# A hybrid Fourier and retention layer on 8 cores: the residual of batch 0 added by VectorE from a second load of x, with plain stores, in place of a DRAM copy and accumulating stores

**Trace summary.** The page is one execution under the profiler, slowest core; times in us unless marked ns, Lnnn a source line. Parts: engine busy times, 40 slices in busy tenths (PEclk is TensorE's granted clock), DMA queues, the critical chain, the costliest instruction groups (busy, mean ns, idle before and its releaser), DMA issues.

```text
span 830.9 us, 13668 instructions; the slowest of 8 cores (821.6 to 830.9 us)
## 1 busy us (share of the span) xinstructions
PE 635.9 (77%) x4272; PEld 364.6 (44%) x4272; DVE 413.4 (50%) x937; ACT 401.9 (48%) x767; POOL 106.1 (13%) x301
## 2 busy tenths in 40 slices
PE   0046755888979876879988898878888768699994
PEld 0033533555545533534444454645545435344442
DVE  0233343475765652521455566676656534313576
ACT  0547542466273651255476756373745511652432
POOL 4000002121212111000012122212121110000000
PEclk9999667999999997989999999999899978999998
DMA  8998007709996008160069987003000071600493
GB/s 125 225 253 223 1 2 95 109 3 172 156 158 98 2 1 123 42 164 2 4 160 216 200 133 100 2 2 102 1 1 2 0 117 43 134 14 1 148 330 156
DMA packets 31315, 79.38 MB, mean 96 GB/s; under 512 B 3846, under 2 KB 14598, under 8 KB 31116
## 3 DMA queue, kind: packets, MB, share of 16 engines
q0 software_dynamic: 15248, 28.88, 23.1%
q1 hardware_dynamic: 15996, 49.62, 22.6%
HBM read 77.99 MB, written 25.17 MB: 124 GB/s over the span
## 4 chain that ended last, share of the span: by engine, by line
PE 53%; ACT 14%; DVE 14%; issue 11%; DMA 6%; SPq 1%; DVEq 1%; ACTq 0%; POOL 0%; POOLq 0%
ACT R L877 13%; PE ps L636 12%; PE ps L706 10%; PE ps L522 7%; PE ps L620 6%; DVE R L1070 5%; DVE R L1062 5%; DMA R<-x 4%; PE ps L643 3%; PE ps L576 2%; DVE R L1066 2%; PE ps L663 2%; PE ps L566 2%; DMA R<-w_in 1%; DVE R L1067 1%
## 5 line engine op out<-in xcount | busy, mean ns | idle before, releaser
L877 ACT ACTIVATE R<-ps 128x384 bf16<-128x384 f32 (+6 forms) x348 | 207.6, 625 | 357.6 <-PE ps L636 108.5
L636 PE MATMUL ps<-R 128*128 128x384 bf16 x1024 | 196.0, 342 | 4.6 <-ACT R L877 4.5
L1062 DVE TENSOR_TENSOR R<-R 128x1024 bf16<-128x1024 bf16 (+4 forms) x212 | 111.8, 566 | 53.4 <-ACT R L877 45.0
L636 PEld LDWEIGHTS ps<-R 128*128 128x128 bf16 x1024 | 100.4, 102 | 67.2 <-issue 17.2
L706 PE MATMUL ps<-R 128*128 128x512 bf16 x512 | 113.3, 379 | 0.0
L486 POOL CAST R<-R 128x128 bf16<-128x128 f32 x240 | 70.4, 293 | 329.8 <-DVE R L1070 329.8
L1070 DVE SCALAR_TENSOR_TENSOR R<-R,ps 128x128 f32<-128x128 f32 x240 | 83.1, 346 | 44.6 <-DVE R L1070 27.1
L877 ACT ACTIVATE R<-R 128x512 bf16<-128x512 bf16 (+7 forms) x164 | 96.5, 625 | 8.4 <-DMA R<-x 4.0
L1062 DVE TENSOR_TENSOR R<-ps,R 128x512 bf16<-128x512 f32 (+2 forms) x82 | 50.7, 634 | 94.3 <-PE ps L551 66.9
L706 PEld LDWEIGHTS ps<-R 128*128 128x128 bf16 x512 | 49.3, 98 | 57.4 <-issue 0.9
L620 PE MATMUL ps<-R 128*128 128x512 bf16 x256 | 71.0, 428 | 0.0
(11 more groups left out here) (70 smaller groups left out, 543.8 us busy)
## 6 DMA issues: line engine op xcount, KB each, us to landing
R<-x SPq DMA_DIRECT2D x48, 512.0 KB, 6.7
out<-R POOLq DMA_DIRECT2D x16, 512.0 KB, 8.2
out<-R SPq DMA_DIRECT2D x16, 512.0 KB, 4.3
R<-w_in POOLq DMA_DIRECT2D x6, 1024.0 KB, 18.4
R<-w_ada POOLq DMA_DIRECT2D x8, 512.0 KB, 20.3
R<-w_out POOLq DMA_DIRECT2D x2, 2048.0 KB, 17.6
R<-R SPq DMA_DIRECT2D x64, 64.0 KB
R<-ctx SPq DMA_DIRECT2D x4, 512.0 KB, 11.6
```

The lines of the kernel that those rows point to most:

```text
L636: ins = e.matmul(ps[t % 2][:, 0:384], M.hT[:, ic, t * 128:(t + 1) * 128], W(ic, 1024 + h * 512, 1408 + h * 512), start=ic == 0, stop=ic == 7)
L877: return e.activation(out=out, in_=in_, func=func, **kw)
L1062: return e.tensor_tensor(out=out, in0=in0, in1=in1, op=op)
```

**Timings so far.**

| what | value |
|---|---|
| median of 3 runs | 834.33 us (832.03 to 836.05) |
| the profiled execution | 832.57 us |
| its span on the slowest core (core 3) | 830.9 us |
| spans of the 8 cores | 821.6 to 830.9 us |
| busy, share of the span: PE, DVE, ACT, POOL | 77%, 50%, 48%, 13% |
| out stage of batch 0 | about 411.5 to 484 us |
| there, in 411 to 447.5 us: PE, DVE, ACT busy; DMA share | 32.94, 19.04, 25.70 of 36.5 us; 0.68 |
| there, in 447.5 to 484 us: PE, DVE, ACT busy; DMA share | 31.09, 23.04, 24.83 of 36.5 us; 0.96 |
| 16 accumulating stores (POOL), 512 KB each, issue to landing | median 8.2 us |
| 16 plain stores of batch 1 (SP), 512 KB each | median 4.3 us |
| 48 loads of x (SP), 512 KB each | median 6.7 us |
| DRAM copy of x, issued at 191.7 us, landed | 59.1 us later |
| HBM read and written by the core | 77.99 MB, 25.17 MB |

**Task.**

```python
shift, scale, gate = adaln_params(c, w_ada, b_ada)
h = modulate(rms_norm(x, g_pre), shift, scale)              # x: (16, 2048, 1024) float32
f_in, f_gate, q, k, v, r_gate = jnp.split(h @ w_in, IN_SPLITS, axis=-1)
...                                                         # rotary, context states
ret = bidirectional_retention(q, k, split_heads(v), decay_logit, st_fwd, st_bwd)
y = concatenate([fourier_branch(f_in, f_gate, w_fourier),
                 gated_retention(ret, r_gate, ret_gn_gain)], axis=-1) @ w_out
return x + gate * rms_norm(y, g_post)
```

**Change tried.** DVE now adds x to batch 0's tiles, from four new SBUF buffers, and SP stores the sums plainly. The eight `y` buffers are split for batch 0 into four for x and four for y. The copy of x in DRAM and the accumulating stores are gone. SP issues the loads and the stores, and the waits at the start of batch 1 follow the new readers of the shared memory.

```diff
--- before.py
+++ after.py
@@ -305,6 +305,7 @@
         self.junk = v16(o + 55808, 1024)
 
         self.y = [v32(o + d, 1024) for d in (2048, 6144, 28672, 32768, 36864, 40960, 45056, 49152)]
+        self.x0, self.y0 = self.y[0:4], self.y[4:8]
         self.xr = [v32(o_WINR + 4096 * i, 1024) for i in range(4)] + [v32(o + d, 1024) for d in (10240, 14336, 18432)]
 
     def take(self, nbytes):
@@ -364,8 +365,6 @@
     q.wait_ge(("xn0", 19))
     dma(out=M.gg_row[0:2, :], in_=M.bgate_d.partition_broadcast(2)).then_inc(s.up("gvec", 0, by=16), 16)
     dma(out=M.gp_row[0:2, :], in_=M.gpost_d.partition_broadcast(2)).then_inc(s.up("gvec", 1, by=16), 16)
-    q.wait_ge(("rgate", 0, 1, 0))
-    dma(out=M.out[0], in_=M.x[0]).then_inc(s.up("xcopy", by=16), 16)
     q.wait_ge(("gg", 1))
     dma(out=M.gg_scr, in_=M.gg_row[0:2, :]).then_inc(s.up("ggw", by=16), 16)
 
@@ -399,8 +398,23 @@
     for r in range(12, 16):
         shuffle(0, r)
     load_GG(0)
-    for t in range(3, NT):
+    for t in range(3, 6):
         load_xb(t)
+
+
+    def load_x0(t):
+        q.wait_ge(("yx", 0, t - 4) if t >= 4 else ("S2", 0, 3, 3))
+        dma(out=M.x0[t % 4], in_=M.x[0, t * 128:(t + 1) * 128, :]).then_inc(s.up("xs%d" % (t % 4), t, by=16), 16)
+
+    for t in range(4):
+        load_x0(t)
+    for t in range(NT):
+        if t + 6 < NT:
+            load_xb(t + 6)
+        q.wait_ge(("yx", 0, t))
+        dma(out=M.out[0, t * 128:(t + 1) * 128, :], in_=M.y0[t % 4]).then_inc(s.up("oy%d" % (t % 4), t, by=16), 16)
+        if t + 4 < NT:
+            load_x0(t + 4)
 
 
     def load_xr(t):
@@ -409,7 +423,7 @@
         elif t < 7:
             q.wait_ge(("out", 1, 3, 0))
         else:
-            q.wait_ge(("yx", t - 7))
+            q.wait_ge(("yx", 1, t - 7))
         dma(out=M.xr[t % 7], in_=M.x[1, t * 128:(t + 1) * 128, :]).then_inc(s.up("xr%d" % (t % 7), t, by=16), 16)
 
     for t in range(4):
@@ -422,12 +436,12 @@
         shuffle(1, r)
     load_GG(1)
     for t in range(NT):
-        q.wait_ge(("yx", t))
+        q.wait_ge(("yx", 1, t))
         dma(out=M.out[1, t * 128:(t + 1) * 128, :], in_=M.y[t % 8]).then_inc(s.up("oz%d" % (t % 8), t, by=16), 16)
         if t + 7 < NT:
             load_xr(t + 7)
     for t in range(NT):
-        q.wait_ge(("oy%d" % (t % 8), 0, t), ("oz%d" % (t % 8), t))
+        q.wait_ge(("oy%d" % (t % 4), t), ("oz%d" % (t % 8), t))
 
 
 
@@ -471,7 +485,7 @@
         def start(h):
 
             if (b, h) == (1, 0):
-                q.wait_ge(("oy6", 0, 14), ("oy7", 0, 15))
+                q.wait_ge(("oy2", 14), ("oy3", 15))
             elif h:
                 q.wait_ge(("out", b, h - 1, 0))
             q.wait_ge(("S0", h))
@@ -488,11 +502,6 @@
 
         retention_order(b, ST=ST)
         if b == 0:
-            q.wait_ge(("xcopy",))
-            for t in range(NT):
-                q.wait_ge(("yn", 0, t))
-                dma(out=M.out[0, t * 128:(t + 1) * 128, :], in_=M.y[t % 8], accum_op=ALU.add).then_inc(
-                    s.up("oy%d" % (t % 8), 0, t, by=16), 16)
             q.wait_ge(("oP", 0, NT - 1))
             for h in range(2, 4):
                 load_head(1, h)
@@ -949,7 +958,7 @@
                 if h >= 2:
                     q.wait_ge(("out", b, h - 2, 0))
                 elif h == 0 and b:
-                    q.wait_ge(("oy0", 0, 8), ("oy1", 0, 9))
+                    q.wait_ge(("yx", 0, 13))
             q.wait_ge(("proj", b, h, t))
             act(M.qkv[h % 2][:, t, :], ps[t % 2][:, 0:384], ACTF.Copy).then_inc(s.up("qkv", b, h, t), 1)
 
@@ -965,7 +974,7 @@
             if h:
                 q.wait_ge(("score", b, h - 1, p), ("QD", b, h - 1, p))
             elif b:
-                q.wait_ge(("oy%d" % (2 + p // 2), 0, 10 + p // 2))
+                q.wait_ge(("yx", 0, 14 + p // 2))
             k = ring.next()
             act(M.QKT[:, p, :, :, :], psb[k].rearrange("p (a c n) -> p a c n", a=2, c=4), ACTF.Copy).then_inc(
                 s.up("XT", b, h, p), 1)
@@ -996,10 +1005,10 @@
             k = t % 2 * 2 if b == 0 else t % 4 * 2
             both = M.PS[:, 512 * k:512 * k + 1024]
             if b == 0:
-                if t >= 8:
-                    q.wait_ge(("oy%d" % (t % 8), 0, t - 8))
+                if t >= 4:
+                    q.wait_ge(("oy%d" % (t % 4), t - 4))
                 q.wait_ge(("oP", b, t))
-                act(M.y[t % 8], both, ACTF.Copy).then_inc(s.up("oc", t), 1)
+                act(M.y0[t % 4], both, ACTF.Copy).then_inc(s.up("oc", t), 1)
             q.wait_ge(("oP", b, t))
             if t >= 4:
                 q.wait_ge(("osd", b, t // 2 - 2))
@@ -1165,7 +1174,7 @@
             if h:
                 q.wait_ge(("out", b, h - 1, 4 * p))
             elif b:
-                q.wait_ge(("oy%d" % (4 + p // 2), 0, 12 + p // 2))
+                q.wait_ge(("oy%d" % (p // 2), 12 + p // 2))
             tt(M.QFB[:, p, :, :, :].rearrange("p s c n -> p s (c n)"),
                M.QKT[:, p, 0:1, :, :].rearrange("p a c n -> p a (c n)").to_broadcast([128, 2, 512]),
                M.QD[:, h, :, :].unsqueeze(2).to_broadcast([128, 2, 4, 128]), ALU.mult).then_inc(
@@ -1259,17 +1268,19 @@
             e.reciprocal(out=M.ors[k % 2], in_=M.osd[k % 2]).then_inc(s.up("ors", b, k), 1)
 
         def YN(t):
-            y, r = M.y[t % 8], M.ors[t // 2 % 2][:, t % 2:t % 2 + 1]
+            r = M.ors[t // 2 % 2][:, t % 2:t % 2 + 1]
             q.wait_ge(("ors", b, t // 2), ("ggr", b))
             if b == 0:
+                y, x, loaded = M.y0[t % 4], M.x0[t % 4], ("xs%d" % (t % 4), t)
                 stt(y, y, r, M.GG[b], ALU.mult, ALU.mult).then_inc(s.up("yn", 0, t), 1)
-                return
-            if t >= 8:
-                q.wait_ge(("oz%d" % (t % 8), t - 8))
-            k = t % 4 * 2
-            stt(y, M.PS[:, 512 * k:512 * k + 1024], r, M.GG[b], ALU.mult, ALU.mult).then_inc(s.up("yn", 1, t), 1)
-            q.wait_ge(("yn", 1, t), ("xr%d" % (t % 7), t))
-            tt(y, y, M.xr[t % 7], ALU.add).then_inc(s.up("yx", t), 1)
+            else:
+                y, x, loaded = M.y[t % 8], M.xr[t % 7], ("xr%d" % (t % 7), t)
+                if t >= 8:
+                    q.wait_ge(("oz%d" % (t % 8), t - 8))
+                k = t % 4 * 2
+                stt(y, M.PS[:, 512 * k:512 * k + 1024], r, M.GG[b], ALU.mult, ALU.mult).then_inc(s.up("yn", 1, t), 1)
+            q.wait_ge(("yn", b, t), loaded)
+            tt(y, y, x, ALU.add).then_inc(s.up("yx", b, t), 1)
 
         out_order(b, RS=RS, SC=SC, EV=EV, ORS=ORS, YN=YN)
```

**Effect.** Run time went up by 0.71%.

With the change the kernel takes 839.07 us (median of 9, 837.46 to 876.39), against 832.46 us (median of 9, 831.08 to 836.05) for the kernel before, measured beside it. The ratio is 1.0071, with a 95% interval of 1.0053 to 1.0089. So the change costs 6.6 us. Some executions of the kernels here were disturbed on one die and took longer: the ratios and their intervals leave them out, while the medians and the upper ends of the ranges contain them.

The account below looks back on a forecast made before the run. In batch 0's out stage PE, the busiest engine, stops every four tiles for DVE's modulating instructions. Delays of 3.2 us plus 0.5 us at batch 1's start give 3.7 us, plus about 1 us for the ring: 839 us, range 833 to 848.

Parts of the forecast that it names:

- The mechanism: Batch 0's out stage: adds lengthen DVE's tile pair by 2.8 us; 1.71 us falls into idle time, 1.1 us is left over.
- three delays: Batch 0's out stage: three of four groups of transposes pass the left-over 1.1 us on to PE, 3.2 us together.
- The start of batch 1: Last pair's adds move batch 1's first rotary work by 3.9 us; about 0.5 us comes through to its transposes.
- The tight ring of y: Batch 0's out stage: with four y buffers and 1.5 MB per tile, some stores land later for ACT; about 1 us.
- The strongest way to the other side: The DRAM copy filled the DMA engines; if half of PE's lost time there was its doing, about 835 us.

**Why the prediction was right, and where its terms were off.**

**The mechanism was right.** The forecast was that an add behind each product makes DVE's work on a tile pair longer than DVE's idle time of 1.71 us before the eight modulating instructions, so that these start 1.1 us late, three times, on the way to PE's transposes. After the change the add is 1.23 us long, the modulating work starts 1.1 us after the transposes that feed it instead of 0.1 us, and PE's stop before the next transposes went from 1.44 to 2.44 us, twice, and to 2.79 us the third time. The main cause of the measured 6.6 us is this: DVE's new adds, which stand in its order ahead of the modulating work. With the adds at full size but the second load of x left out, the kernel still took 838.14 us and its out stage (from the first to the last product with w_out, on most cores) 77.4 us, of 78.1 us with the load and 71.8 us before. With adds over half of the features, which fit into the 1.71 us, PE's first such stop was 1.44 to 1.45 us on all eight cores, as before.

**The forecast of three delays, 3.2 us in all, was right in size.** With PE's stops partly filled by dummy products, so that the clock did not fall, the out stage took 74.8 to 75.4 us, 3.0 to 3.5 us above the 71.8 us before. The stops themselves grew by 1.0, 1.0 and 1.35 us.

**A term was missing: the granted clock.** The sum counted the delay as waiting time only. The longer stops also brought the granted clock down to 1.2 GHz, twice on most cores, where the stage had run at 2.4 GHz throughout. The transposes behind such a stop took 1.01 us where they took 0.61 us, and sixteen products 4.7 us where they took 3.47 us. Filling the stops with dummy products took 3.0 us off the stage in the median and brought the kernel from 839.07 to 835.38 us. So about half of the stage's loss is the wait and half is the clock. The Trainium skill, "TensorE: Matmul & The Clock Gate", Part 1, describes these two levels and says that a hardware block chooses between them by how busy PE has been recently. The trace agrees: the clock records hold these two levels alone, the lower one stands in this stage only behind lengthened stops, and the weight loads (LDWEIGHTS) of these products took at most 98 ns before and up to 152 ns after.

**The start of batch 1 was right within its size.** Forecast was that 0.5 us of DVE's last adds would reach batch 1's first transposes. From the end of batch 0's last transposes to batch 1's first ones went 11.94 us before (484.11 to 496.05) and 12.75 us after (488.24 to 500.99), with 0.66 us of it PE waiting for DVE: 0.8 us.

**The tight ring of y was put at about 1 us, and no such cost is shown in the changed kernel.** The forecast was that with four y buffers and more traffic some stores would land too late for ACT. Leaving out the second load took only 0.7 us off the stage, and the stops put that down to shorter gaps in front of the adds. But the forecast did not see how the ring stands to the adds. It is no further small term, it is a limit hidden behind them: with the adds cut to 8 of 1,024 features the stores landed after 8.8 us on the profiled core, ACT waited 13.9 us for them, the stage was still at 74.8 us in the median and the kernel at 835.21 us. Only with the adds cut and the second load left out as well did the stage come to 71.5 us.

**The strongest way to the other side, time won by the missing DRAM copy, is neither shown nor refuted.** The forecast priced it at about 4 us (835 instead of 839 us). With the copy put back the kernel took 841.34 us, about 2 us more than without, at overlapping intervals, and the out stage began 1.1 us later in the mean, while single cores scatter by 3 us. The best estimate is 2 us or less, and it stays open.

**The total came out near by luck.** The forecast of 839 us was the earlier median of 834.33 us plus 4.7 us. Measured was 832.46 plus 6.6 us: the base was 1.9 us lower, and the increase was 1.9 us larger. In the increase the clock's 3.0 us were missing and the ring's 1 us was too much. The stage's 6.3 us and the 0.8 us at the start of batch 1 make 7.1 us, 0.5 us more than the measured 6.6 us; no run says where these 0.5 us went.

**What to carry to other kernels.**

Before work is put on an engine that is half idle, look at what stands behind it in that engine's order: only the idle time directly ahead of a step that another engine waits for is free, and here that was 1.71 us of it, not 31 us of 73. When a stop of PE gets longer, price the clock as well as the wait; here it about doubled what the out stage lost. And when a cost is taken away and only part of it returns, look for the limit that was next in line (here the landing of stores in a ring of four) before the first cause is given up.

**What the hardware showed that was not expected.**

- Equal stops of PE did not act equally on the clock. After the change every core had stops of 2.44, 2.44 and 2.79 us, about 20 us apart. Behind the first the granted clock fell on seven of the eight cores, behind the second on one, behind the third on all. In the kernel with half adds one core had stops of 2.17, 2.10 and 2.83 us and no step. The stops of 1.44 us in the kernel before had no step on any of the eight cores. What decides is not shown.
- Filling 1.1 us of such a stop with products whose results are thrown away kept the clock up on all eight cores, and made the kernel 3.7 us faster (839.07 to 835.38 us).
- In the out stage the profiled core moved 288 GB/s in the mean, at a DMA share of 0.86, with all eight cores in the same stage (281 to 292 GB/s by core); plain stores landed after 5.5 us in the median at that rate and after 3.6 us at 173 GB/s. The rate alone does not set this: with small adds the profiled core also moved 288 GB/s, and its stores landed after 8.8 us. The Trainium skill, "DMA: Bandwidth & Descriptors", Bandwidth, puts about 358 GB/s as each core's part when two cores stream from the same memory; the mean is below that, while single slices of the stage reached 422 GB/s.
